# Contracting the low parts of the queries over 64 rows in place of 128 zero-padded ones

## The edit

The low parts of a head stay in its own 64 rows, two heads sharing a tile, and both the weights and the streamed operand of the correction product are cut to these 64 rows. The zeroed rows, the memsets that wrote them, the waits for them and the tile `stick_q_lo2` are gone. The product over 128 rows that comes before each correction stays as it is.

```diff
-        q_lo = place("q_lo", [P, HEADS, SEQ], F32R, at=X0 + 8 * KB)
-        stick_q_lo2 = place("stick_q_lo2", [P, 2, SEQ], F32R, at=TWO)
+        q_lo = place("q_lo", [P, MT, SEQ], F32R, at=X0 + 8 * KB)
...
-            zero_rows(0, lambda rows, x: stick_q_lo2[rows, x, :])
...
-            pool.wait_ge(S["o_lo_ready"], O_DONE[0])
-            pool.wait_ge(S["windows_summed"], 1)
-            zero_rows(2, lambda rows, x: q_lo[rows, x, :])
-            pool.wait_ge(S["sb_out"], HEADS)
-            zero_rows(4, lambda rows, x: q_lo[rows, 2 + x, :])
...
-                        ins = vec.scalar_tensor_tensor(out=low(own, x), in0=src[own], scalar=scale,
+                        ins = vec.scalar_tensor_tensor(out=q_lo[own, tiles, :], in0=src[own], scalar=scale,
...
             def sb_logits(h):
+                r = slice(64 * (h % 2), 64 * (h % 2) + 64)
...
-                    mm(dst[:, a:a + w], k_stack[:, h, j * P:(j + 1) * P], (q_lo, stick_q_lo2)[h // 2][:, h % 2, j * P:SEQ],
+                    mm(dst[:, a:a + w], k_stack[r, h, j * P:(j + 1) * P], q_lo[r, h // 2, j * P:SEQ],
                        start=False, stop=False, skip_group_check=True)
...
                 for h in range(HEADS):
+                    r = slice(64 * (h % 2), 64 * (h % 2) + 64)
                     mm(bank[2 + h][:, 0:w], q_stack[:, h, b * P:(b + 1) * P], k_stack[:, h, 0:w],
                        start=True, stop=False)
-                    mm(bank[2 + h][:, 0:w], q_lo[:, h, b * P:(b + 1) * P], k_stack[:, h, 0:w],
+                    mm(bank[2 + h][:, 0:w], q_lo[r, h // 2, b * P:(b + 1) * P], k_stack[r, h, 0:w],
                        start=False, stop=True).then_inc(S["logits_filled"], 1)
...
-                        pe.wait_ge(S["rows_zeroed"], 4)
...
-                        pe.wait_ge(S["rows_zeroed"], 6)
```

More of the change, by code:

```diff
@@ L165, in hybrid_layer @@
         a_lo = place("a_lo", [P, FF_PART, SEQ], F32R, at=L0 + FF_PART * SEQ * 4)
-        TWO = top[0]
         two = place("two", [P, 2, SEQ])
@@ L241, in hybrid_layer @@
             iw_turned iw_ready ik_hi_ready iq_hi_ready iq_stacked idx_filled relu_ready relu_used
-            signs_ready q_hi_ready k_hi_ready stacks_ready rows_zeroed
+            signs_ready q_hi_ready k_hi_ready stacks_ready
             qk_scaled qk_turned qk_evac
@@ L349, in link @@
                 pool.wait_ge(S["pool_step"], steps[0])
[L351 to L356, removed]
             link(pool.memset(ident[:, :], 0.0))
@@ L381, in _ @@
                 pool.dma_start(pw[(g % 2) * 64:(g % 2) * 64 + 64, g // 2, :], pool_w[0, g]).then_inc(S["pw_in"], 16)
-            pool.wait_ge(S["const_made"], 6)
-            zero_rows(0, lambda rows, x: stick_q_lo2[rows, x, :])
             pool.wait_ge(S["ws_in"], 16)
@@ L784, in constants, with stack_low @@
                     link(vec.tensor_scalar(ramp[:, i, :], ramp[:, i, :], window[:, i:i + 1], None, ALU.mult))
-            def stack_low(queries, src, heads, low, scale):
+            def stack_low(queries, src, heads, tiles, scale):
                 for x in range(2):
@@ L977, in slot @@
                         dve.wait_ge(S["q_hi_ready"], MT + 1)
-                        stack_low(True, qT, lambda x: slice(x, HEADS, 2), lambda own, x: q_lo[own, x:HEADS:2, :], 1.0)
+                        stack_low(True, qT, lambda x: slice(x, HEADS, 2), slice(0, MT), 1.0)
                         dve.wait_ge(S["k_hi_ready"], MT + 1)
@@ L1014, in _ @@
                         b = (fill_at[c] + j) % 2
-                        stack_low(what == "sq", bank[b], lambda x: 2 * j + x,
-                                  lambda own, x: (q_lo, stick_q_lo2)[j][own, x, :], SCALE).then_inc(taken[b], 1)
+                        stack_low(what == "sq", bank[b], lambda x: 2 * j + x, j, SCALE).then_inc(taken[b], 1)
                 if not D_SLOT <= c < D_SLOT + HEADS + 1:
```

## The program it belongs to

```python
def stick_breaking_attention(q, k, v):
    ...
        z = jnp.einsum('bthd,bshd->bhts', qb, k).astype(jnp.float32) * scale
...
def sparse_indexed_attention(q, k, v, q_idx, k_idx, w_idx, q_norm, k_norm):
    ...
        logits = jnp.einsum('bthd,btkhd->bhtk', qb, k_sel).astype(jnp.float32) * scale
```

## Where the time went without the edit

| | |
|---|---|
| median of 3 runs | 830.6 us (830.27 to 831.86) |
| profiled execution, its own time | 830.6 us |
| span of the profiled execution | 828.9 us |
| TensorE products busy | 807.3 us, 97% of the span, 3993 instructions |
| weight loads busy | 673.4 us, 81% |
| VectorE busy | 393.1 us, 47% |
| ScalarE busy | 330.1 us, 40% |
| GpSimd busy | 59.6 us, 7% |

### Profiler output for the unedited kernel

One profiled execution on the slowest core, in us unless ns is written; L12 is line 12 of the kernel. 1 busy time (PEld: TensorE's weight loads), 2 busy tenths in 40 slices (PEclk: granted clock), 3 DMA queues, 4 the chain that ended last, 5 costly groups with the idle time before them and its releaser, 6 DMA issues.

```text
span 828.9 us, 9864 instructions
## 1 busy us (share of the span) xinstructions
PE 807.3 (97%) x3993; PEld 673.4 (81%) x3993; DVE 393.1 (47%) x547; ACT 330.1 (40%) x407; POOL 59.6 (7%) x71
## 2 busy tenths in 40 slices
PE   3999999999999999999999999999999999999998
PEld 3899887877778888878788888888888888888886
DVE  5536978655678565242465733333323323333231
ACT  5435444688834554422323544334311122222110
POOL 6000040000000320040320000000000000000000
PEclk9999999999999999999999999999999999999999
DMA  7453222221133131532142133332333333222231
GB/s 250 124 156 88 67 85 72 76 74 52 51 102 101 52 102 51 204 102 102 51 150 79 51 105 98 101 101 101 102 101 102 102 102 99 83 85 89 96 107 51
DMA packets 63748, 80.14 MB, mean 97 GB/s; under 512 B 1684, under 2 KB 51936, under 8 KB 63712
## 3 DMA queue, kind: packets, MB, share of 16 engines
q1 hardware_dynamic: 63376, 79.18, 30.3%
q0 software_dynamic: 336, 0.46, 0.2%
HBM read 75.96 MB, written 2.10 MB: 94 GB/s over the span
## 4 chain that ended last, share of the span: by engine, by line
PE 79%; issue 13%; DVE 3%; POOL 3%; DMA 1%; ACT 1%; SPq 0%; DVEq 0%; POOLq 0%
PE bank L1135 24%; PE bank L1137 24%; PE bank L1136 24%; POOL merged L421 3%; PE bank L1296 1%; PE bank L1305 1%; DVE w_lo L731 1%; DMA x_sb<-in_x_dram 1%; PE bank L1210 1%; PE bank L1236 1%; PE bank L1280 0%; DVE s L876 0%; PE bank L1282 0%; PE bank L1254 0%; DVE h_lo L1054 0%
## 5 line engine op out<-in xcount | busy, mean ns | idle before, releaser
L1135 PE MATMUL bank<-h_hi,w_hi 128*128 128x512 f32 (+1 forms) x712 | 275.3, 387 | 1.8 <-DVE h_lo L1054 1.6
L1137 PE MATMUL bank<-h_hi,w_lo 128*128 128x512 f32 (+1 forms) x712 | 273.8, 385 | 0.0
L1136 PE MATMUL bank<-h_lo,w_hi 128*128 128x512 f32 (+1 forms) x712 | 273.6, 384 | 0.0
L1135 PEld LDWEIGHTS bank<-h_hi,w_hi 128*128 128x128 f32 x712 | 133.8, 188 | 29.1 <-issue 2.1
L731 DVE TENSOR_TENSOR w_lo<-raw,w_hi 128x2048 fp32r<-128x2048 f32 (+1 forms) x43 | 95.7, 2226 | 128.3 <-ACT w_hi L441 127.9
L1137 PEld LDWEIGHTS bank<-h_hi,w_lo 128*128 128x128 f32 x712 | 133.7, 188 | 26.8
L1136 PEld LDWEIGHTS bank<-h_lo,w_hi 128*128 128x128 f32 x712 | 133.8, 188 | 25.9
L441 ACT ACTIVATE w_hi<-raw 128x2048 fp32r<-128x2048 f32 (+1 forms) x47 | 87.4, 1860 | 97.9 <-PE bank L1137 96.6
L1101 DVE TENSOR_TENSOR w_lo<-raw,w_hi 128x2048 fp32r<-128x2048 f32 x22 | 50.4, 2292 | 95.4 <-ACT w_hi L700 95.4
L1135 PE MATMUL bank<-w_hi,h_hi 128*128 128x256 f32 (+1 forms) x224 | 70.5, 315 | 0.9 <-DVE k_stack L795 0.9
L1137 PE MATMUL bank<-w_hi,h_lo 128*128 128x256 f32 (+1 forms) x224 | 70.2, 313 | 0.0
(11 more groups left out here) (200 smaller groups left out, 821.3 us busy)
## 6 DMA issues: line engine op xcount, KB each, us to landing
raw<-in_w_in_dram SPq DMA_DIRECT2D x26, 1024.0 KB, 5.2
raw<-in_w_ffn_gate_dram SPq DMA_DIRECT2D x11, 1024.0 KB, 5.3
raw<-in_w_ffn_up_dram SPq DMA_DIRECT2D x11, 1024.0 KB, 5.3
raw<-in_w_ffn_down_dram SPq DMA_DIRECT2D x10, 1024.0 KB, 5.1
raw<-in_w_branch_dram SPq DMA_DIRECT2D x4, 1024.0 KB, 4.9
raw<-in_w_out_dram SPq DMA_DIRECT2D x4, 1024.0 KB, 5.0
x_sb<-in_x_dram SPq DMA_DIRECT2D x4, 512.0 KB, 4.9
x_sb<-in_x_dram SPq DMA_DIRECT2D x1, 2048.0 KB, 10.6
```

The costliest lines, as they stand in the source:

```text
L1135: mm(dst, l_hi, r_hi, start=start, stop=False)
L1136: mm(dst, l_hi, r_lo, start=False, stop=False)
L1137: return mm(dst, l_lo, r_hi, start=False, stop=stop)
```

## Timing with the edit

The edit cost 1.4% of the run time.

The changed kernel takes 841.8 us (median of 4 runs, 840.3 to 844.7) against 830.8 us before (4 runs, 830.3 to 831.9): slower by 11.0 us, ratio 1.0136 with a 95% interval from 1.0111 to 1.0161. The span of the profiled execution goes from 828.9 to 839.3 us, 10.4 us.

A forecast was written before the change was run, and what follows sets the result against it. The prediction took TensorE's queue to bound the kernel where the change acts. 32 corrections at 0.14 + 0.10 = 0.24 us each add 7.7 us, from 830.6 to 838 us; range 830.3 to 841.5 us.

The forecast's parts named there:

- What bounds the kernel: From 117 to 330 us TensorE bounds the kernel, waiting for data only twice, 0.9 and 0.3 us.
- What is removed: Six memsets and two waits for them go; no TensorE wait there is on a memset, so worth nothing on the path.
- Half the rows give nothing back: In the 32 correction products, the row count gives nothing back; a 512-column product of 128 rows holds TensorE 0.24 us.
- The price of a correction: Each of the 32 64-row products costs 0.14 + 0.10 = 0.24 us more, 7.7 us in all.
- The 0.14: Excess per product, from eight products with 64 columns of weights: 2.29 us where 1.20 was expected, 1.09 us over.
- The 0.10: Cost of leaving the shape: the full product behind the eight narrow ones takes 0.34 us, its like 0.24.
- The way to the other side: Rival: only narrowing columns disturbs weight loads; 64 rows with 128 columns stream as before, 830.6 us; within 0.2%: chance 0.22.

## Afterwards

### Why the direction was right and the size was short

The main cause: each correction, the product of a query's low part with the key's high part, now takes 64 rows and stands between products over 128 rows, and at a change of shape TensorE loses up to 0.20 us, which nothing hides, since it is the engine that sets the time. In the attention block of 512 columns each product, the unchanged ones included, takes 0.43 us from start to start where it took 0.23. Two changes for each of 32 corrections add up to 10.2 us in the trace; the kernel became 11.0 us slower, 830.8 to 841.8 us. With the corrections back over all 128 rows and the rest of the change kept, it took 831.3 us; with 64 rows but four corrections in a row, 16 changes of shape in place of 64, it took 832.1 us (the kernel before, measured beside both, 831.6).

- **What bounds the kernel.** The forecast had TensorE's queue set the time here. It holds: its two waits in the stretch of the logits, 0.9 and 0.3 us, are the same after the change, and its busy time rose by 9.9 us, from 807.3 to 817.2 us.
- **What is removed.** The forecast gave memsets, waits and the second tile no value. It holds: without them, and with full rows, the ratio to the kernel before is 0.9995 (0.9986 to 1.0005).
- **Half the rows give nothing back.** The forecast took a product over 64 rows to be no shorter than one over 128. In this interleaved order it holds: no correction takes less than before. Where four corrections stand together in an attention block, two in different halves of the rows run at once (0.67 us for four of 512 columns), a gain that this order can't have. The Trainium skill, page "TensorEngine Tiling (Array Packing)", section "Key Properties", says that different tiles can load and multiply in parallel; the trace agrees, with products starting two by two and four loads of 0.18 us each within 0.30 us.
- **The price of a correction: the step that failed.** The forecast put 0.24 us on each, 0.14 as for a product with 64 columns of weights and 0.10 for leaving the shape, 7.7 us in all and 838 us with an upper bound of 841.5. It measured 10.2 / 32 = 0.32 us: 1.08 / 4 = 0.27 in the stick-breaking slots and 5.86 / 16 = 0.37 in the attention blocks. Both terms were read wrongly. The 0.14 were the mean excess of eight such narrow products that follow one another, put down to weight loads that no product hides. The trace of the kernel before shows another reason (the product ahead of the eight, and the second and the third of them, each in a narrow window):

```profile
177.79 0.39 PE L1137 MATMUL bank<-h_hi,w_lo 128*128 128x512 f32 x1
...
178.59 0.59 PE L1305 MATMUL bank<-beta,sv 128*64 128x512 f32 x1
179.02 0.49 PE L1305 MATMUL bank<-beta,sv 128*64 128x384 f32 x1
```

With no change of shape before it, the second takes 0.43 us until the third starts, 0.23 being the time of 512 columns with full weights; the third, with 384 columns, takes 0.32 (to 179.34) in place of 0.17 to 0.19. The excess goes with the columns; it isn't a price for entering a shape, and it is luck that its mean lay near one. The 0.10 were only the part of a change that lies behind the new product's start (0.11 us); another 0.09 us pass ahead of it and count to the product before. The kernel before shows them too: the full product ahead of the eight takes 0.32 us (177.79 to 178.11) in place of 0.23. In the attention blocks of 256 columns and more one change is about 0.20 us, and a pair 0.40. The Trainium skill, page "TensorEngine Tiling (Array Packing)", section "Key Properties", says that changing the tiling mode drains TensorE; the 0.09 us ahead of the load agree with it.
- **Why not 64 x 0.20 = 12.8 us.** In a stick-breaking slot the eight changes cost 1.08 us and not 1.6. There a short bf16 product, which adds a mask, stands between each correction and the next full product. The correction pays both of its sides, 0.43 us in place of 0.24 for 512 columns, but behind it the mask takes 0.04 us (150.90 to 150.94) as before, without the 0.11 us of a new shape. Before the change too the full product of 384 columns behind a mask took 0.26 us until the next start (150.46 to 150.72), where one in the attention block took 0.17 to 0.19, so some of that cost was in the kernel already; why the mask itself pays nothing wasn't isolated. In the attention block of 128 columns the eight changes cost 1.13 us, as products there were 0.11 us apart before, the same as those of 256 columns (0.12), and had time in hand.
- **The way to the other side.** The rival had 64 rows with all 128 columns of weights stream as before, at 830.6 us. It fell: the rows alone do it.

### What to carry to other kernels

Zeros that fill a contraction up to 128 rows cost TensorE nothing in this kernel's order, while cutting a product to 64 rows between products of 128 cost 0.27 to 0.37 us a product, up to 0.2 us at each side. Even in a row, four such products in one half of the rows gained nothing: 0.84 us with the change of shape, where the same four over 128 rows took 0.63. If products over 64 rows are wanted, put many of them in a row, heads of both halves together (here they wrote different banks; one bank for both wasn't tried). Price such a change by counting the changes of shape, and read the price from both sides of one: from the product before it as well as from the one behind it. A price read as a mean over products of several widths may be a price per column: look at them one by one.

### What the runs showed that was not expected

- Four 64-row products of 512 columns, two in each half of the rows, took 0.66 to 0.67 us with the change of shape in it, whether the halves came in turn or one half came twice and then the other.
- Rows fewer than 128 aren't the price by themselves. In the kernel before, four products over 96 rows stand between full ones and take 0.70 us for 4 x 384 columns (61.21 to 61.91), 0.175 us each, as much as the full ones of 384 columns in the attention block (0.17 to 0.19 us):

```profile
61.09 0.28 PE L1137 MATMUL bank<-w_hi,h_lo 128*128 128x256 f32 x1
61.21 0.86 PE L1236 MATMUL bank<-ik_stack,iq_stack 96*128 96x384 f32 x4
61.91 0.28 PE L1135 MATMUL bank<-w_hi,h_hi 128*128 128x256 f32 x1
```
